# Taking a prefix state from its end in three blocks, with seven row buffers, in a hybrid decoder layer on eight cores

### What is the reference?

```python
def gla(q, k, v, log_a, s0):
    ...
    cum = jnp.cumsum(log_a...)                 # over the tokens of a chunk
    k_out = kc * jnp.exp(cum[:, :, -1:] - cum)
    decay = jnp.exp(cum[:, :, -1])
    ...
    s = decay[..., None] * s + jnp.einsum('bjhd,bjhe->bhde', k_o, v_i)

log_a = jax.nn.log_sigmoid(b_r @ b_wa + b_ba) / 16
```

### What was edited?

The prefix rows are taken in the order 4, 5, 6, 7, 2, 3, 0, 1, in blocks of 512, 256 and 256 tokens; each block's exponents are formed with the running end sum of the blocks behind it (gend), so that its keys can be decayed at once, transposed (kp_tr) and copied (kob_prefix) per block. The row products of the first three output tiles are split in two parts: rows of the first two blocks, then of the third. There are seven f32 row buffers for the first seven tiles (four of them in the space of hT). The magnitude of the gate input is taken on ScalarE (Abs) in place of the clamp on VectorE. The two tables ws_f and wss_f are loaded after the prefix rows, and the key and decay weights come from arrays laid out contiguously on the host; the key slab is requested once tile 3 has landed. The last gate blocks' decay and z stand among the row products. Filler matmuls are placed anew. M, the final state and all other outputs are the same quantities as before.

```diff
-PB = [(0, 512), (512, 512)]
+PB = [(0, 512), (512, 256), (768, 256)]
+PRE_ROWS = (4, 5, 6, 7, 2, 3, 0, 1)
...
+KP_GROUPS = [((0, 1), (2,)), ((0, 1, 2),), ((0, 1, 2),)]
...
-SLABS = {"k": ("in", C_BK, 384, 0, None), "q": ("in", C_BQ, 384, 1, ("M_mm", 15)), "v0": ("in", C_BV, 384, 2, ("M_mm", 15)),
+SLABS = {"k": ("k", 0, 384, 0, None), "q": ("in", C_BQ, 384, 1, ("M_mm", 15)), "v0": ("in", C_BV, 384, 2, ("M_mm", 15)),
...
+        xf_pre = [sb(f"xf{i}", [128, D], F32) for i in range(3, 7)]
+        ex_p = [sb("ex_p2", [128, 512], F32)]
+        assert place["at"] <= H0 + 2 * 16 * NT
...
-        xf = [sb(f"xf{i}", [128, D], F32) for i in range(3)]
+        xf = [sb(f"xf{i}", [128, D], F32) for i in range(3)] + xf_pre
...
+        kout_p = sb("kout_p", [128, 3, 512], BF16)
+        kob_p = sb("kob_p", [128, 8, 384], BF16)
...
+        def xbuf(i):
+            return i if i < 7 else (i - 7) % 3
...
-                if g == "p":
-                    warm((br + 1) % 3, 4)
-                else:
-                    warm((br + 1) % 6, 4 if b == 0 else 8)
...
             for i in range(4):
-                warm(5, 24 if i == 1 else 8)
+                warm(12)
                 rows_tr(i)
-            warm(5, 6)
+            warm(6)
             pe.wait_ge(S["w_r"], at("w_r"))
             pe.wait_ge(S["cdma"], last("cdma"))
-            banks(0, 1, 2)
+            def kp_tr(b):
+                pe.wait_ge(S["kout"], at("kout", "p", b, 2))
+                t0, n = PB[b]
+                k0 = 256 if b == 2 else 0
+                for j, cs in enumerate(KP_GROUPS[b]):
+                    tb = (j + b) % 2
+                    free(f"T{tb}")
+                    for t in range(n // 128):
+                        for i, c in enumerate(cs):
+                            at0 = (t * len(cs) + i) * 128
+                            ins = pe.transpose(out=T[tb][:, at0:at0 + 128], in_=kout_p[:, c, k0 + t * 128:k0 + (t + 1) * 128], identity=ident[:])
+                    ins.then_inc(S["kp_tr"], up("kp_tr", b, j))
+                    held[f"T{tb}"] = ("kob_p", b, j)
             decay("p", 0)
+            warm(4)
             z("p", 0)
+            warm(8)
             wk = slab("k")
-            banks(3, 4, 5)
-            for c in range(3):
-                keys("p", 0, c, wk)
-                rows_tr(4 + c)
-            rows_tr(7)
-            banks(0, 1, 2)
-            warm(0, 8)
+            keys("p", 0, 0, wk)
+            rows_tr(4)
+            keys("p", 0, 1, wk)
+            rows_tr(5)
+            keys("p", 0, 2, wk)
             decay("p", 1)
+            rows_tr(6)
             z("p", 1)
+            kp_tr(0)
             for c in range(3):
                 keys("p", 1, c, wk)
-            warm(0, 14)
+            rows_tr(7)
+            warm(6)
+            decay("p", 2)
+            warm(4)
+            kp_tr(1)
+            z("p", 2)
+            for c in range(3):
+                keys("p", 2, c, wk)
             rows_tr(8)
-            banks(3, 4, 5, 0, 1, 2)
-            for c in range(3):
-                warm(0, 8)
-                rows_tr(9 + c)
-                free(f"T{c % 2}")
-                pe.wait_ge(S["kout"], at("kout", "p", 1, c))
-                for t in range(8):
-                    ins = pe.transpose(out=T[c % 2][:, t * 128:(t + 1) * 128], in_=kout_p[:, c, t * 128:(t + 1) * 128], identity=ident[:])
-                ins.then_inc(S["kp_tr"], up("kp_tr", c))
-                held[f"T{c % 2}"] = ("kob_p", c)
-            pe.wait_ge(S["kob_p"], at("kob_p", 2))
-            for k in range(16):
-                b = take(("M", k))
-                for t in range(8):
+            def m_part(k, t0, t1):
+                if t0 == 0:
+                    take(("M", k))
+                b = bank_of["M", k]
+                for t in range(t0, t1):
                     ins = pe.matmul(P[b][:, 0:384], lhsT=x_tok[:, t, k * 128:(k + 1) * 128], rhs=kob_p[:, t, :], start=(t == 0), stop=(t == 7))
-                ins.then_inc(S["M_mm"], up("M_mm", k))
-                held[b] = ("Ma" if k % 2 == 0 else "Md", k)
-                if k % 3 == 2:
-                    rows_tr(12 + k // 3)
-            for b in range(3):
-                decay("m", b)
-                z("m", b)
+                if t1 == 8:
+                    ins.then_inc(S["M_mm"], up("M_mm", k))
+                    held[b] = ("Ma" if k % 2 == 0 else "Md", k)
+            pe.wait_ge(S["kob_p"], at("kob_p", 1, 0))
+            for k in range(3):
+                m_part(k, 0, 6)
+            kp_tr(2)
+            rows_tr(9)
+            pe.wait_ge(S["kob_p"], at("kob_p", 2, 0))
+            for k in range(3):
+                m_part(k, 6, 8)
+            for k in range(2, 16):
+                if k > 2:
+                    m_part(k, 0, 8)
+                if k % 2 == 0:
+                    rows_tr(9 + k // 2)
+                if k in (6, 12):
+                    decay("m", k // 6 - 1)
+                if k in (8, 14):
+                    z("m", (k - 2) // 6 - 1)
+            decay("m", 2)
+            warm(8)
+            z("m", 2)
             for c, b in main_blocks():
...
+                def magnitude(c):
+                    i = zs.index((g, b, c))
+                    act.wait_ge(S["z_mm"], at("z_mm", g, b, c))
+                    if i >= 2:
+                        act.wait_ge(S["gtl"], at("gtl", *zs[i - 2]))
+                    act.activation(out=gte[i % 2][:, 0:n], in_=P[bank_of["z", g, b, c]][:, 0:n], func=AF.Abs).then_inc(S["zc"], up("zc", g, b, c))
+                magnitude(0)
+                magnitude(1)
                 for c in range(3):
                     i = zs.index((g, b, c))
+                    if c == 2:
+                        magnitude(2)
                     act.wait_ge(S["zc"], at("zc", g, b, c))
...
+            def kob_prefix(b):
+                t0, n = PB[b]
+                nt = n // 128
+                for j, cs in enumerate(KP_GROUPS[b]):
+                    w = len(cs) * 128
+                    act.wait_ge(S["kp_tr"], at("kp_tr", b, j))
+                    act.copy(out=kob_p[:, t0 // 128:t0 // 128 + nt, cs[0] * 128:cs[0] * 128 + w],
+                             in_=T[(j + b) % 2][:, 0:nt * w].rearrange("p (t d) -> p t d", t=nt)).then_inc(S["kob_p"], up("kob_p", b, j))
...
                 square(i)
             r_copy("p", 0)
+            square(4)
             softplus("p", 0)
-            for i in range(4, 8):
-                square(i)
+            for c in range(3):
+                prefix_decay(0, c)
+            square(5)
+            square(6)
             r_copy("p", 1)
+            square(7)
             softplus("p", 1)
-            for b in range(2):
-                for c in range(3):
-                    prefix_decay(b, c)
-            for i in range(8, 11):
-                square(i)
+            kob_prefix(0)
             for c in range(3):
-                square(11 + c)
-                kob_prefix(c)
+                prefix_decay(1, c)
+            square(8)
+            r_copy("p", 2)
+            softplus("p", 2)
+            kob_prefix(1)
+            for c in range(3):
+                prefix_decay(2, c)
+            square(9)
+            kob_prefix(2)
             for k in range(0, 16, 2):
                 m_scale(k)
-                if k in (2, 6, 10):
-                    square(14 + (k - 2) // 4)
-            for b in range(3):
-                r_copy("m", b)
-                softplus("m", b)
+                if k <= 12:
+                    square(10 + k // 2)
+                if k in (6, 12):
+                    r_copy("m", k // 6 - 1)
+                if k in (8, 14):
+                    softplus("m", (k - 2) // 6 - 1)
+            r_copy("m", 2)
...
                 dve.wait_ge(S["gtl"], at("gtl", g, b, c))
-                dve.scalar_tensor_tensor(out=gtl[i % 2][:, 0:n], in0=P[bank_of["z", g, b, c]][:, 0:n], scalar=-1.0, in1=gtl[i % 2][:, 0:n],
-                                         op0=ALU.mult, op1=ALU.max).then_inc(S["sp"], up("sp", g, b, c))
+                dve.scalar_tensor_tensor(out=gtl[i % 2][:, 0:n], in0=P[bank_of["z", g, b, c]][:, 0:n], scalar=0.0, in1=gtl[i % 2][:, 0:n],
+                                         op0=ALU.min, op1=ALU.subtract).then_inc(S["sp"], up("sp", g, b, c))
                 dve.wait_ge(S["sp"], at("sp", g, b, c))
                 if g == "p":
-                    if b:
-                        dve.wait_ge(S["G"], at("G", g, 0, c))
                     dve.tensor_tensor_scan(out=G_p[:, c, t0:t0 + n], data0=ones_b[:, 0:n], data1=gtl[i % 2][:, 0:n],
-                                           initial=G_p[:, c, t0 - 1:t0] if b else 0.0, op0=ALU.mult, op1=ALU.subtract).then_inc(S["G"], up("G", g, b, c))
+                                           initial=0.0, op0=ALU.mult, op1=ALU.add).then_inc(S["G"], up("G", g, b, c))
                 else:
+                    if b == 0 and c == 0:
+                        dve.wait_ge(S["kp_tr"], last("kp_tr"))
```

(155 more changed lines are left out.)

1 line of the change is left out of this document (added).

### Where does the old version spend its time?

The page is one execution under the profiler, slowest core; times in us unless marked ns, Lnnn a source line. Parts: engine busy times, 40 slices in busy tenths (PEclk is TensorE's granted clock), DMA queues, the critical chain, the costliest instruction groups (busy, mean ns, idle before and its releaser), DMA issues.

```text
span 781.3 us, 12489 instructions; the slowest of 8 cores (764.0 to 781.3 us)
## 1 busy us (share of the span) xinstructions
PE 706.3 (90%) x4545; PEld 409.1 (52%) x4545; DVE 293.9 (38%) x513; ACT 220.6 (28%) x453; POOL 222.2 (28%) x290
## 2 busy tenths in 40 slices
PE   5778869999999999898978887889899999999995
PEld 2333436556666567564645664655565554444442
DVE  0555536684100201442442342433252454433334
ACT  3152544353111312211112441316851111112112
POOL 7141343312000301754624473623222110000001
PEclk9889979999999999999999998999999999999998
DMA  9854180695360397998769389977915922443522
GB/s 219 153 202 138 53 270 2 84 189 73 72 96 1 38 197 107 175 160 163 153 155 151 43 115 128 128 115 85 185 33 132 207 46 75 162 161 119 205 109 108
DMA packets 81902, 97.78 MB, mean 125 GB/s; under 512 B 4641, under 2 KB 75826, under 8 KB 77106
## 3 DMA queue, kind: packets, MB, share of 16 engines
q0 software_dynamic: 60272, 44.11, 41.2%
q1 hardware_dynamic: 21570, 52.87, 21.1%
HBM read 125.18 MB, written 15.89 MB: 181 GB/s over the span
## 4 chain that ended last, share of the span: by engine, by line
PE 61%; DMA 19%; ACT 5%; issue 5%; DVE 5%; POOL 3%; SPq 1%; DVEq 0%; ACTq 0%; POOLq 0%
PE P L321 19%; PE P L707 16%; PE P L327 12%; DMA ss<-S0f 10%; DMA ck<-ckT 4%; PE P L431 3%; DMA wss_f<-wsTs 2%; PE T L344 2%; PE P L334 2%; PE P L355 1%; DMA bias_s<-biasS 1%; PE P L456 1%; PE P L690 1%; POOL Sb L1407 1%; ACT Pf L906 1%
## 5 line engine op out<-in xcount | busy, mean ns | idle before, releaser
L321 PE MATMUL P<-hT,W 128*128 128x384 bf16 x1536 | 264.2, 330 | 1.9 <-ACT branchT L777 1.9
L321 PEld LDWEIGHTS P<-hT,W 128*128 128x128 bf16 x1536 | 150.9, 99 | 98.8 <-issue 8.2
L707 PE MATMUL P<-wo,branchT 128*128 128x512 bf16 x576 | 124.6, 379 | 0.0
L327 PE MATMUL P<-W,hT 128*128 128x384 bf16 x576 | 95.1, 326 | 0.0
L707 PEld LDWEIGHTS P<-wo,branchT 128*128 128x128 bf16 x576 | 56.3, 98 | 67.5
L327 PEld LDWEIGHTS P<-W,hT 128*128 128x128 bf16 x576 | 56.1, 98 | 36.3
L777 ACT ACTIVATE branchT<-P 128x384 bf16<-128x384 f32 x48 | 23.2, 491 | 116.0 <-PE P L321 111.8
L1249 DVE TENSOR_TENSOR ysl<-P,xres 128x512 f32<-128x512 f32 x36 | 24.9, 691 | 75.0 <-PE P L707 75.0
L334 PE MATMUL P<-ones_b,ident 128*128 128x512 bf16 x128 | 35.2, 426 | 8.7 <-POOL maskT L1323 7.6
L939 ACT ACTIVATE xres<-ysl 128x2048 f32<-128x2048 f32 x8 | 15.3, 1910 | 95.3 <-DVE ysl L1249 95.3
L1388 POOL TENSOR_SCALAR Vp<-vb,blockmask 128x768 bf16<-128x768 bf16 x16 | 37.2, 2325 | 7.0 <-PE P L545 7.0
(11 more groups left out here) (186 smaller groups left out, 855.8 us busy)
## 6 DMA issues: line engine op xcount, KB each, us to landing
W<-w_in POOLq DMA_DIRECT2D x14, 1536.0 KB, 16.6
xf<-xpre SPq DMA_DIRECT2D x8, 1024.0 KB, 9.0
xf<-xp SPq DMA_DIRECT2D x8, 1024.0 KB, 7.0
wo<-w_out POOLq DMA_DIRECT2D x4, 2048.0 KB, 31.3
xres<-xp SPq DMA_DIRECT2D x8, 1024.0 KB, 5.4
yp<-ysl SPq DMA_DIRECT2D x8, 1024.0 KB, 4.0
S0f<-s SPq DMA_DIRECT2D x16, 288.0 KB, 6.3
ss<-S0f SPq DMA_DIRECT2D x16, 288.0 KB, 4.2
```

Of the source, the lines that this page charges most:

```text
L321: ins = pe.matmul(P[b][0:m, 0:n], lhsT=w[:, k, c0:c0 + m], rhs=act_T[:, k, t0:t0 + n], start=(k == 0), stop=(k == 15))
L327: ins = pe.matmul(P[b][:, 0:n], lhsT=act_T[:, k, t0:t0 + 128], rhs=w[:, k, c0:c0 + n], start=(k == 0), stop=(k == 15))
L707: ins = pe.matmul(P[b][:, 0:512], lhsT=branchT[:, k, t * 128:(t + 1) * 128], rhs=wo[q][:, k, :], start=(k == 0), stop=(k == 15))
```

### How long did it take before?

| what | value |
|---|---|
| median of 3 runs | 789.86 us |
| profiled execution | 782.34 us, span 781.3 us |
| spans of the cores | 764.0 to 781.3 us |
| TensorE busy | 706.3 us (90%) |
| VectorE, ScalarE, GpSimd busy | 293.9, 220.6, 222.2 us |
| chain that ended last | TensorE 61%, DMA 19% |

### What did the forecast say?

The opening, first 161 us, was taken as bound by waits and filler, not TensorE. About 34 + 48 + 46 make 128 us, some 33 less; a fifth given back leaves 26 less, from 785 to 790 to about 761 us, range 750 to 776.

### Faster or slower?

The kernel now needs 0.84% more time.

The changed kernel takes 790.05 us (median of 20 runs, 785.17 to 874.93), the kernel before 783.87 us (median of 20, 779.43 to 878.54). The ratio is 1.0084 with a 95% interval of 1.0059 to 1.0109: 0.8% slower, where 3% faster was forecast. The profiled execution of the changed kernel took 794.84 us and has a span of 793.8 us, so it is among the longer ones.

A forecast was written before the change was run, and what follows sets the result against it.

The forecast's parts named there:

- a fifth: Share of the some 33 us gain given back for waits in ScalarE's fixed order and a faster row supply, leaving 26.
- First keys at 34 us: Opening: first prefix key product at about 34 us instead of 41.68, 6 to 8 less, if the slab is not late.
- 48 us from there to the row products: First keys to row products: about 48 us instead of 72.3, filled by key products and transposes, some 8 us waits and filler.
- 46 us for the rest: Row products to main stage: about 46 us against 47.0; products still 23.4, two decay blocks and more row transposes moved in.
- What the opening gains reaches the end almost whole: From 160.97 us on TensorE hardly stops, so the opening stage's loss or gain should reach the kernel's end almost whole.
- Waits and fillers: Opening: not bound by TensorE, much of it waits and filler matmuls, the fillers 35.2 us in the whole span.
- The strongest way to no gain: Opening: key slab lands after rows 4 to 6, first key product slips past 50 us, kernel ends at 782 us.

### Why was the prediction wrong?

The prediction summed three parts: first prefix key product at about 34 us, 48 us from there to the first row product, 46 us from there to the main stage, together 128 us where the kernel before needed 161; it gave back a fifth and forecast 26 us less, 761 us. It measured 790.05 us. The parts below are those of each kernel's slowest core, unless a mean is named.

- **First keys at 34 us: measured 40.72 us.** The kernel before had 41.68. The features did start 6.2 us earlier, as forecast (15.70 us instead of 21.89), and the prefix decay 4.1 us earlier, at 30.33 us instead of 34.40, so that the gates' matmuls ended at about 37.6; but the key slab, which is asked for only once row tile 3 has landed, was not there before 40.7. Of the 6 to 8 us expected, 4 came and 3 of them went to the slab.
- **48 us from there to the row products: measured 42.6.** Three blocks whose keys are decayed at once, with the next block's work under the gates of the last one, bring the first row product to 83.3 us; it was forecast at 82 and stood at 113.94. The mechanism held. That the time came out within 1.3 us is in part luck: the first keys were 6.7 us late, and this part 5.4 us short.
- **46 us for the rest: measured 76.3. This is the step that failed, by 30 us, and it is the main cause.** The prediction moved two decay blocks and the row transposes in among the row products and kept the products' old price of 23.4 us, as if only TensorE had to be filled.

  Of the 76.3 us TensorE was busy for 53.4 and waited 22.8. An estimate from the shortest rows of each kind of work in this stage gives 45 to 48 us at the full clock; so the forecast of 46 had next to nothing for waits, and the slow clock cost some 5 to 8 us of the busy time. The waits come from the other engines, which run in fixed orders too.

  ScalarE's square of row tile 10 and of each later one stood behind the scaling of a row product, so no tile could be prepared ahead of the products; and VectorE's gates of a block stood ahead of the features of a tile that TensorE needed first. TensorE waited 10.2 us for scaled rows (2.9 of them for tile 9, whose square stood behind exponentials of the prefix) and 12.5 us for features, much the same on all eight cores. Behind such waits its granted clock was 0.50, and 16 transposes took 2.15 us instead of 1.05.

  The two orders turned round show that this is the cause of two thirds of the miss: with the features put ahead of the gates the main stage started 11.2 us earlier and the kernel took 780.24 us; with two squares put ahead as well it started 20.1 us earlier in all, and the kernel took 771.82 us, 0.9856 of before (0.9789 to 0.9924, four timed runs). Even then the stage took 57.4 us in the mean of the cores and not 46, and the kernel was 11 us above the forecast: 8.5 us of waits were left on its slowest core, 4.3 of them behind the gates of one block.

  The sum did set aside a fifth for ScalarE's order and for a row supply that must keep a faster pace. The right place, then, at a quarter of its size: 7 us for what was 30. VectorE's order, which cost the larger waits, it did not name. The Trainium skill (PSUM — Partial Sum Buffer, Engine vs sequencer instructions) says that the queues of ScalarE, VectorE and GpSimd are strictly first in, first out; the trace agrees with it, since the square of row tile 12 stood behind a scaling for which ScalarE had idled 6.57 us, until the row product was done.
- **"What the opening gains reaches the end almost whole" held.** Of the 20.1 us by which the best of these kernels brings the main stage forward, 18.2 us show in the median against the changed kernel; of the 11.2 us of the other, 9.8. The rows named for it end at the main stage and don't show that TensorE hardly stops behind it: on the slowest core of the kernel before it idles some 43 of the 620 us there.
- **Waits and fillers were seen as the time to be won.** Up to the row products that held: fillers fell there from 30.3 to 20.5 us, and TensorE's idle time from 30.8 to 17.5. It was in the stage behind that TensorE's idle time grew, from 0.7 to 22.9 us.
- **The strongest way to no gain was named as a late key slab.** The slab came at 40.7 us and cost those 3 us; it was not the cause.

That the kernel is not merely equal but 0.8% slower is explained in part. The cores' mean span over the timed runs is 5.8 us longer (779.8 against 774.0 us), and 2.4 of these are the later start of the main stage. The remaining 3.4 us lie behind it, and their cause stays open. It is not the new place of the tiles in memory alone (with their old places 790.80 us) and not the two new arrays alone (without them the later stages took as long, and the opening 13 us more). The profiles exaggerate it: they show 613.6 us behind the start before the change and 622.4 after it, where the timed runs give 615.6 and 619.0. Some of the rest has a place. A run of 16 VectorE instructions around the first tiles of the spatial gating takes, in the mean of the cores, 24.0 us in each of three kernels with the old opening (as it was, with idle matmuls added, with other data layouts) and 25.8 to 26.6 in the five with the new one, 1.8 to 2.6 more. There VectorE waits for the bias tables, and the issue of the first of them on SyncE took 0.42 to 0.43 us on every core with the old opening and up to 2.28 us on many cores with the new. Why the new opening, over 400 us earlier, has this effect is not shown.

### What carries over to other kernels?

When work is moved into a stage that one engine fills, write down for every engine in what order it will run the old and the new work there, and for each item what must have come before; the stage can then cost the longest loop through these orders, not the busiest engine's sum: here 76.3 us, where TensorE's own work is 45 to 48. Work that only needs data that lie ready (a square, a feature tile) goes ahead of work that waits for the engine it feeds; two places were enough here, with three row buffers in rotation, and then the row loads were the next to be waited for. And judge a stage by its start and end in the mean of all cores, over more than one execution: here one profile's 613.6 us was 2 us below what the timed runs of the same kernel give, and the other's 622.4 was 3.4 above.

### What did the runs show of the hardware?

- Idle time costs twice. A wait of 5.17 us was followed by 16 row products in 4.51 us, where 16 take 2.77 at the full granted clock, 2.4 GHz; the granted clock was 0.50, the lower level of 1.2 GHz, in the 2 us behind the wait, 0.60 over the next 4.4 us, and 1.00 after that. In the first 160 us it stood at the lower level for 20.6 us in the mean of the cores in the kernel before, for 36.3 us in the changed kernel, and for 20.1 us with both orders turned round. The Trainium skill (TensorE: Matmul & The Clock Gate, What's actually happening) has it that the throttled clock is the default and that activity releases the throttle; the trace agrees: low behind the wait, full again once matmuls had run.
- A transfer's layout can decide what it takes from its neighbours. The same 1.5 MB slab from a contiguous array landed in 20.7 us where the strided one took 31.5, and the rows and tables that were asked for at the same time landed later: the last table at 31.5 us instead of 20.5. The opening grew by 7.4 us, in a kernel in which otherwise only the decay weights' layout and 32 bytes of placement were changed.
- 64 KB in 2048 pieces of the software queue landed 20.8 us after their issue beside a row queue with pauses, and 41.7 us after it beside one without; the same 64 KB from a contiguous array landed in 10.9 and 11.2 us.
